# Gated recurrence inside the attention stage: the decays by products in place, in 18 blocks

### What is the reference?

```python
f = lb + (1.0 - lb) * jax.nn.sigmoid(fr)          # forget gate, per key channel
rk, rlogf = 1.0 - f, jnp.log(f)
...
b = jnp.cumsum(logf, axis=1)
diff = b[:, :, None] - b[:, None, :]
decay = jnp.exp(jnp.where(causal, diff, -jnp.inf))
scores = jnp.einsum('bthk,bshk,btshk->bths', q, k, decay)
o = einsum(scores, v) + jnp.einsum('bthk,bhkv->bthv', q * jnp.exp(b), S0)
S = jnp.exp(b_last)[..., None] * S0 + jnp.einsum('bshk,bshv->bhkv', k * jnp.exp(b_last[:, None] - b), v)
```

### What was edited?

The forget gates are no longer turned into logarithms and summed. Queries are first multiplied by their own forget gate. `totals` holds the product of the gates over runs of 2, 4, 8, ... tokens, each from two of the one before. The levels now run from the finest (6) to the coarsest (0): at each, queries `B[:, 0:4]` and keys `K` themselves enter TensorE; then `grow` multiplies, in place, the late half's queries by the total of the early half and the early half's keys by the total of the late half. After level 0 they are what chunk outputs and states need. A level is four steps of one head and one bank each, with the two banks in turn, and `grow` of a head pair stands ahead of the pair's copies into `Asc`. Levels stand in blocks 1 to 7, the chunks in 8 to 12, the sample states in 8 to 16, the squares and the output gate of the recurrence in 14 to 17, and the merge's first units come behind them; the loop has 18 steps. The 1 - f of the keys moves to ScalarE, ahead of the stage, where the logarithms were. The first chunk's state is a copy, its output leaves the empty state out.

```diff
-    STEPS = 20
-    rec = ["v_sample", "k_sample", ("diagonal", 0), ("diagonal", 1), ("v_turn", 3), ("v_turn", 4)]
-    rec += [("level", lev, hp) for lev in range(7) for hp in range(2)]
+    STEPS = 18
...
+    rec = [("diagonal", h) for h in range(4)] + [("tail", 7)]
+    for lev in range(6, -1, -1):
+        rec += [("level", lev, h) for h in range(4)]
+        rec += {6: [("tail", 6)], 5: [("tail", 5)], 4: [("tail", 4)], 3: [("tail", 3)], 2: [("v_turn", 3)],
+                1: [("v_turn", 4)], 0: ["v_sample", "k_sample"]}[lev]
...
+    LEVEL_OF = {1 + n: 6 - n for n in range(7)}
+    PE_AHEAD = {0: [("diagonal", 0), ("diagonal", 1)]}
+    PE_AMID = {0: [("diagonal", 2), ("diagonal", 3)]}
+    PE_BEHIND = {0: [("tail", 7)], 5: [("v_turn", 3)], 6: [("v_turn", 4)], 7: ["v_sample", "k_sample"]}
+    ACT_AHEAD, ACT_BEHIND = {}, {5: [("v_turn", 3)], 6: [("v_turn", 4)], 7: ["v_sample", "k_sample"]}
+    DVE_AHEAD = {0: [("diagonal", 0), ("diagonal", 1), ("forget_queries", 0)]}
+    DVE_BEHIND = {0: [("diagonal", 2), ("diagonal", 3), ("forget_queries", 1), ("tail", 7), "forget_tail", ("total", 1)],
+                  1: [("total", 2), ("total", 3)], 2: [("total", 4), "total_tail", ("total", 5)],
+                  3: [("total", 6), ("total", 7)]}
+    for n, lev in LEVEL_OF.items():
+        PE_AHEAD[n] = [("level", lev, 0), ("level", lev, 1)]
+        PE_AMID[n] = [("level", lev, 2), ("level", lev, 3)]
+        DVE_AHEAD[n] = [("grow", lev, 0), ("scores", lev, 0), ("scores", lev, 1)]
+        tail = [("tail", lev)] if lev >= 3 else []
+        PE_BEHIND[n] = tail + PE_BEHIND.get(n, [])
+        DVE_BEHIND[n] = [("grow", lev, 1), ("scores", lev, 2), ("scores", lev, 3)] + tail + DVE_BEHIND.get(n, [])
+        if tail:
+            DVE_BEHIND[n].append(("grow_tail", lev))
+    for c in range(5):
+        PE_AMID[8 + c] = [("decayed", c)]
+        PE_BEHIND[8 + c] = [("rec_out", c), ("state", c)]
+        ACT_BEHIND[8 + c] = [("decayed", c)]
+        ACT_AHEAD[9 + c] = [("rec_out", c)]
+        DVE_BEHIND[8 + c] = [("state", c)]
+    for h in range(4):
+        PE_BEHIND[8 + 2 * h] = PE_BEHIND.get(8 + 2 * h, []) + [("rank1", h)]
+        DVE_BEHIND[9 + 2 * h] = DVE_BEHIND.get(9 + 2 * h, []) + [("sample_state", h)]
+        if h < 3:
+            DVE_BEHIND[9 + 2 * h].append(("v_blk", h + 1))
+        ACT_BEHIND[14 + h] = [("rec_square", h)]
+        DVE_BEHIND[14 + h] = DVE_BEHIND.get(14 + h, []) + [("rec_gate", h)]
+    DVE_BEHIND[8] = [("v_blk", 0), ("state", 0)]
+    DVE_BEHIND[17].append("att_lo")
+    ACT_BEHIND[17] = ["att_hi"] + ACT_BEHIND[17]
+    SAMPLE_OF = {10: 0, 12: 1, 14: 2, 16: 3}
...
-        def rec_full(n):
-            return rec[n][0] in ("diagonal", "level")
         def rec_tile(name):
             n = REC[name]
-            return work[1][:, :] if rec_full(n) else work[1][:, 512 * (n % 2):512 * (n % 2) + 512]
+            return work[1][:, 512 * (n % 2):512 * (n % 2) + 512]
...
                 for h in range(4):
-                        wait_rec_filled(sync, L, ("level", 6, 1))
-                        wait(sync, "tail_filled", L, 5, 5)
+                        wait_unit(sync, L, UC + 15)
                         hold(sync)
                     else:
                         sync.wait_ge(S["s0_stored"], L * 64 + 16 * (h - 1))
                         hold(sync)
-                        wait(sync, "pv_filled", L, BLOCKS, 14 + h)
+                        wait(sync, "pv_filled", L, BLOCKS, 11 + 2 * (h - 2))
...
                 def rec_begin(name):
-                    if n >= 1 and (rec_full(n) or rec_full(n - 1)):
-                        wait_rec_drained(pe, L, rec[n - 1])
...
+                def level(lev, h):
+                    ps = rec_begin(("level", lev, h))
+                    if lev == 6:
+                        wait(pe, "q_ready", L, 2, h // 2 + 1)
+                    else:
+                        wait(pe, "grown", L, 28, 4 * (5 - lev) + 2 * (h // 2) + 2)
+                    for c in range(4):
+                        mm = pe.matmul(ps[:, c * P:(c + 1) * P], K[:, h, c * P:(c + 1) * P], B[:, h, c * P:(c + 1) * P],
                                        start=True, stop=True)
-                    rec_finish(mm, ("level", lev, hp))
...
                 # PE, behind the loop over the blocks
-                def att_unit(n):
-                    unit(UP + n, n % 2, 4, att_hl, 0, n % 2, OP // 2 + n // 2, first=needed(L))
-                att_unit(0)
-                late_sample(2)
-                att_unit(1)
-                rank1(3)
-                att_unit(2)
-                late_sample(3)
-                att_unit(3)
...
                 finish(mm, "rec_sums")
-                att_unit(4)
+                wait(pe, "att_hi", L, 4, 4)
+                wait(pe, "att_lo", L, 4, 4)
+                hold(pe)
+                def att_unit(n):
+                    unit(UP + n, n % 2, 4, att_hl, 0, n % 2, OP // 2 + n // 2, first=needed(L))
+                for n in range(3):
+                    att_unit(n)
                 for h0 in (0, 2):
...
-                            act.activation(log_f[:, h, :], B[:, 4 + h, 0:TP], ACT.Ln).then_inc(S["log_forget"], 1)
+                            act.activation(K[:, h, :], B[:, 4 + h, :], ACT.Identity, scale=-1.0, bias=C("ones")[:, 0:1])\
+                                .then_inc(S["keys"], 1)
...
-                def level_exp(lev, half):
-                    hs, w = HALVES[lev], (512 if HALVES[lev] >= 16 else TP)
-                    wait(act, "lev_diff", L, 14, 2 * lev + half + 1)
-                    at = X[lev % 3][:, :, 0:w].rearrange("p h (b c) -> p h b c", c=2 * hs)
-                    at = at[:, :, :, 0:hs] if half else at[:, :, :, hs:]
-                    act.activation(at, at, ACT.Exp).then_inc(S["lev_exp"], 1)
...
-                def level_diff(lev, half):
-                    xv, bv, qv, kv, hs, w = level_views(lev)
-                    if lev == 0 and half == 0:
-                        wait(vec, "decay_sum", L, 20, 20)
-                    mid = bv[:, :, :, hs - 1:hs].broadcast_to((P, 4, w // (2 * hs), hs))
-                    if half == 0:
-                        TT(xv[:, :, :, hs:], bv[:, :, :, hs:], mid, ALU.subtract).then_inc(S["lev_diff"], 1)
-                    else:
-                        TT(xv[:, :, :, 0:hs], mid, bv[:, :, :, 0:hs], ALU.subtract).then_inc(S["lev_diff"], 1)
-                def level_product(lev, half):
-                    xv, bv, qv, kv, hs, w = level_views(lev)
-                    wait(vec, "lev_exp", L, 14, 2 * lev + half + 1)
-                    if half == 0:
-                        TT(xv[:, :, :, hs:], xv[:, :, :, hs:], qv[:, :, :, hs:], ALU.mult).then_inc(S["lev_ready"], 1)
-                    else:
-                        TT(xv[:, :, :, 0:hs], xv[:, :, :, 0:hs], kv[:, :, :, 0:hs], ALU.mult).then_inc(S["lev_ready"], 1)
...
+                def forget_queries(hp):
+                    at = slice(2 * hp, 2 * hp + 2)
...
+                    TT(B[:, at, 0:512], B[:, at, 0:512], B[:, 4 + 2 * hp:6 + 2 * hp, 0:512], ALU.mult)\
+                        .then_inc(S["q_ready"], 1)
...
+                def totals_step(n):
+                    if n > 1:
+                        wait(vec, "totals_ready", L, 8, n - 1 if n < 5 else n)
+                    count = (512 >> n) + (16 >> n if n < 4 else 0)
+                    below = total(n - 1, 0, 2 * count).rearrange("p h (j e) -> p h j e", e=2)
+                    dst = total(n, 0, count) if n < 7 else last_decay[:, :, 0:4]
+                    TT(dst, below[:, :, :, 0], below[:, :, :, 1], ALU.mult).then_inc(S["totals_ready"], 1)
+                def total_tail():
+                    TT(last_decay[:, :, 4:5], total(3, 64, 65), total(3, 65, 66), ALU.mult).then_inc(S["totals_ready"], 1)
...
+                def grow_views(lev, heads, lo, hi):
+                    hs, n = HALVES[lev], HALVES.index(1) - lev
+                    runs = total(n, lo // hs, hi // hs)[:, heads, :].rearrange("p h (j e) -> p h j e", e=2)
+                    return [hs, (hi - lo) // (2 * hs), runs] + [a[:, heads, lo:hi].rearrange("p h (j c) -> p h j c", c=2 * hs)
+                                                               for a in (B[:, 0:4, :], K)]
+                def grow(lev, hp):
+                    hs, count, runs, queries, keys = grow_views(lev, slice(2 * hp, 2 * hp + 2), 0, 512)
+                    n = HALVES.index(1) - lev
+                    for h in (2 * hp, 2 * hp + 1):
+                        wait_rec_filled(vec, L, ("level", lev, h))
+                    if n and hp == 0:
+                        wait(vec, "totals_ready", L, 8, n if n < 5 else n + 1)
+                    TT(queries[:, :, :, hs:], queries[:, :, :, hs:], runs[:, :, :, 0:1].broadcast_to((P, 2, count, hs)), ALU.mult)\
+                        .then_inc(S["grown"], 1)
+                    TT(keys[:, :, :, 0:hs], keys[:, :, :, 0:hs], runs[:, :, :, 1:2].broadcast_to((P, 2, count, hs)), ALU.mult)\
```

(141 more changed lines are left out.)

202 lines of the change are left out of this document (62 added, 140 removed).

### What did one profiled run look like?

One profiled execution on the slowest core, in us unless ns is written; L12 is line 12 of the kernel. 1 busy time (PEld: TensorE's weight loads), 2 busy tenths in 40 slices (PEclk: granted clock), 3 DMA queues, 4 the chain that ended last, 5 costly groups with the idle time before them and its releaser, 6 DMA issues.

```text
span 2072.5 us, 39545 instructions
## 1 busy us (share of the span) xinstructions
PE 1962.2 (95%) x15332; PEld 1853.8 (89%) x15332; DVE 1177.9 (57%) x2152; ACT 772.6 (37%) x1207; POOL 755.9 (36%) x418
## 2 busy tenths in 40 slices
PE   6999999888899999999999999998889999999998
PEld 5888999776799999999998879997677899999998
DVE  4577788676466442145346787885755664412531
ACT  4344222466233333222433442234653344322222
POOL 2642357200144334434465223661001444444443
PEclk9999999889899999999999999997898999999999
DMA  6332245202323332332251323441033333233322
GB/s 167 96 85 69 72 115 174 81 2 84 114 87 92 91 88 77 99 91 74 82 160 44 93 61 82 144 144 60 1 103 97 103 92 91 83 92 99 92 77 85
DMA packets 310123, 188.80 MB, mean 91 GB/s; under 512 B 15992, under 2 KB 295768, under 8 KB 308976
## 3 DMA queue, kind: packets, MB, share of 16 engines
q1 hardware_dynamic: 300368, 160.31, 27.4%
q0 software_dynamic: 4224, 16.78, 2.4%
q10 hardware_dynamic: 5408, 10.03, 1.4%
HBM read 167.27 MB, written 17.97 MB: 89 GB/s over the span
## 4 chain that ended last, share of the span: by engine, by line
PE 78%; DVE 9%; issue 5%; ACT 4%; POOL 3%; DMA 1%; POOLq 0%; DVEq 0%; SPq 0%; ACTq 0%
PE acc L865 63%; PE work L1258 3%; PE work L824 2%; POOL w_lo L708 2%; PE work L1206 1%; POOL k_sel L775 1%; PE work L1007 1%; DVE std L1996 1%; PE work L1110 1%; PE acc L1174 1%; PE work L1293 1%; ACT pT L1796 1%; DVE sc L2197 1%; DVE mix L2650 1%; ACT w_hi L1466 1%
## 5 line engine op out<-in xcount | busy, mean ns | idle before, releaser
L708 POOL TENSOR_TENSOR w_lo<-raw,w_hi 128x1024 fp32r<-128x1024 f32 (+3 forms) x290 | 622.5, 2147 | 1195.3 <-ACT w_hi L1466 1190.6
L865 PE MATMUL acc<-normed,w_hi 128*128 128x268 f32 (+2 forms) x5568 | 946.3, 291 | 9.1 <-POOL w_lo L708 4.2
L865 PEld LDWEIGHTS acc<-normed,w_hi 128*128 128x128 f32 x5568 | 786.0, 191 | 35.0 <-issue 25.7
L1466 ACT ACTIVATE w_hi<-raw 128x1024 fp32r<-128x1024 f32 (+1 forms) x286 | 289.0, 1011 | 910.7 <-PE acc L865 910.7
L865 PE MATMUL acc<-normed,w_lo 128*128 128x268 f32 (+2 forms) x2784 | 579.8, 288 | 0.0
L865 PEld LDWEIGHTS acc<-normed,w_lo 128*128 128x128 f32 x2784 | 439.0, 190 | 0.1
L865 PE MATMUL acc<-hidden,w_hi 128*128 128x268 f32 (+1 forms) x1408 | 228.9, 285 | 0.0
L865 PEld LDWEIGHTS acc<-hidden,w_hi 128*128 128x128 f32 x1408 | 195.0, 188 | 0.0
L865 PE MATMUL acc<-hidden,w_lo 128*128 128x268 f32 (+1 forms) x704 | 142.9, 284 | 0.0
L2687 DVE TENSOR_TENSOR hidden<-act_f,hidden 128x536 f32 (+1 forms) x44 | 91.6, 2082 | 52.8 <-ACT hidden L1886 52.8
L2680 DVE TENSOR_TENSOR silu<-silu,rnorm 128x536 f32<-128x536 f32 (+1 forms) x44 | 83.5, 1898 | 59.2 <-ACT silu L1883 59.2
(11 more groups left out here) (350 smaller groups left out, 2733.8 us busy)
## 6 DMA issues: line engine op xcount, KB each, us to landing
raw<-in_w_in_dram SPq DMA_DIRECT2D x90, 512.0 KB, 3.9
raw<-in_w_gu_dram SPq DMA_DIRECT2D x88, 512.0 KB, 3.8
raw<-in_w_down_dram SPq DMA_DIRECT2D x32, 384.0 KB, 3.2
raw<-in_w_down_dram SPq DMA_DIRECT2D x32, 320.0 KB, 3.2
raw<-in_w_o_dram SPq DMA_DIRECT2D x16, 512.0 KB, 3.7
gate_scratch<-gate_out ACTq DMA_DIRECT2D x16, 268.0 KB, 3.5
normed<-gate_scratch SPq DMA_DIRECT2D x2, 2144.0 KB, 9.5
gate_scratch<-gate_out ACTq DMA_DIRECT2D x16, 260.0 KB, 2.9
```

What stands on the lines that cost most here:

```text
L708: pool.tensor_tensor(w_lo[s][:, 0:kt, :], raw[slot][:, 0:kt, :], w_hi[s][:, 0:kt, :].bitcast(f32), ALU.subtract).then_inc(lo_done, 1)
L865: mm = pe.matmul(acc[o][:, half, 0:count], w[s][:, k, :], mov[:, part, k0 + k, t0:t0 + count], start=start and n == 0, stop=stop and n == ...
L1466: act.activation(w_hi[slot % 2][:, 0:kt, :], raw[slot][:, 0:kt, :], ACT.Copy).then_inc(hi_done, 1)
```

### How long did it take before?

| what | value |
|---|---|
| profiled execution, its own time / its span | 2075.49 us / 2072.5 us |
| granted TensorE clock, mean of the span | 0.968 |
| busy over the span: PE, PEld, DVE, ACT, POOL | 95%, 89%, 57%, 37%, 36% |
| first attention block of layer 0, first VectorE operation (mask and maximum, L2576) | 398.12 us |
| first diagonal product on TensorE (L1248) | 408.23 us |
| first and last level product (L1258) of layer 0 on TensorE | 427.8 us, 497.6 us |
| chain of waits from 400 to 600 us, by line | PE L1258 16.3%; PE L865 15.5%; issue 7.4%; PE L1206 6.4% |
| ACT exponentials of the levels (L1706), layer 0 | 15.4 us in 14, 1102 ns each |
| DVE scans (L2438), layer 0 | 5.8 us in 20 |
| one mask-and-maximum operation on DVE (L2576), width 128 / 256 / 384 / 512 | 0.29 / 0.42 / 0.55 / 0.69 us |

### What was expected?

No engine was taken as full; latencies between TensorE, VectorE and ScalarE set the beat, afterwards a ring through two banks. 5 us before the merge and 12 behind it make 17 a layer, 35 in all: 2037 us, 2013 to 2061.

### What happened to the run time?

The edit cost 1.2% of the run time.

The changed kernel takes 2099.05 us, the median of three runs (2097.35 to 2100.19), against 2071.74 us before: ratio 1.0121, 95% interval 1.009 to 1.0151. It is slower by 27 us. The profiled execution has a span of 2096.0 us (before 2072.5), so the traces differ by 23.5 us.

The account below looks back on a forecast made before the run.

Parts of the forecast that it names:

- Chunk blocks 8 to 12 take about 7 us each: In the attention stage of each layer, behind the levels: each of these five blocks takes about 7 us.
- The ring of a level: In the levels: a pair's products wait for the last pair's copies, these for growth; about 8 us a level.
- an estimate of 0.65: In the levels: each of four half-size VectorE products that replace operations of 1.24 us takes 0.65 us.
- Blocks 13 to 17: In the attention stage, between the chunk blocks and the first merge unit: about 29 us together.
- it goes on with 534: First merge unit of layer 0: starts near 534 us instead of 538.99, only 5 us sooner.
- Behind the first merge unit: Sample products and a rank-one update leave the units, root and reciprocal go under three units: 12 us a layer gained.
- The rival named in the prediction: In the levels: the ring takes 11 us instead of 8, with a lower clock: 2079 us; slower had chance 0.08.

Follow-up runs that it names:

- the filler: The changed kernel with 20 products of constants, results unused, on TensorE at the end of blocks 9 and 11: 2089.16 us, ratio 1.0087.

### Why was the prediction wrong?

**Forecast: faster by 35 us, 2037 us, in 2013 to 2061; measured 2099 us.** The main cause of the outcome is the order of VectorE's queue in the chunk blocks. With VectorE's mask and maximum of block n+2 (the attention's scores) taken ahead of the recurrence's chunk and sample steps, and nothing else changed, the kernel took 2065.5 us: 34 us less by the medians, 30 by the ratios to the kernel before, and no longer slower than that (ratio 0.9974). It removes the whole loss against the kernel before, but not the whole error of the forecast, which the points below share out.

**The step that failed: "Chunk blocks 8 to 12 take about 7 us each".** The prediction gives no working for it and no term for one engine waiting for another in these blocks. Measured from score product to score product, these five blocks took 60 us in the changed kernel (473.5 to 533.9), and 43.5 us with the masks ahead (471.3 to 514.8). Before the change the same chunk steps stood where hardly any score product was still to come. In the changed kernel they stand amid the attention. There VectorE waits for the last TensorE product of block n (state), then works off 4.5 us of state, sample state and the values for the next rank-one update, and TensorE waits for the mask behind these before the first product of block n+1. TensorE stood for 5.7 and 6.0 us behind blocks 9 and 11, where the sample steps are, and at most 0.7 us behind the other chunk blocks, 12.7 us a layer in all. With the masks ahead TensorE is busy 40.9 of the 43.5 us, so the five blocks still take more than the 35 forecast: the TensorE work of such a block was taken too small (in block 10 chunk output, state, sample product and rank-one update alone are 6.8 us: 1.95 + 1.9 + 1.0 + 1.98).

**The clock was not in the sum.** From 475 to 568 us the granted clock is 0.75 on average against 0.90 before, a mix of stretches at 2.4 GHz (1.00) and at 1.2 GHz (0.50); the rank-one update takes 3.62 instead of 1.98 us in one block, the last two blocks' transposes 1.94 instead of 1.09 us. Behind a stop it is low because of the stop: with 20 products of constants put into each of the two stops, the clock from 515 to 525 us rose from 0.67 to 1.00, and the kernel took 2089.2 us (intervals overlap). The Trainium skill, in the page "TensorE: Matmul & The Clock Gate", section "Part 1: The HAM clock gate", says that the clock is halved or full by how busy TensorE has recently been; the traces agree as to this stop (0.67 against 1.00). The rest is open. With the masks ahead the clock still fell at 508.8 us, with no gap over 0.4 us on TensorE from 490 us on. With the sample products widened from 1 to 128 columns on top of that, the kernel went from 2065.5 to 2056.6 us, but in layer 0 the slow stretch only began later and the first merge unit came no sooner.

**The ring of a level: the right mechanism, 9 us too small.** A level was priced as growth, copies and products of one head pair after the other, through two banks. Forecast was about 8 us for a level and 66 us for block 0 and seven levels. The starts of the coarse levels are 8.0 to 8.1 us apart (450.67, 458.81 and 466.91 us for the first growth product), those of the three finest 9.3 to 10.8 us: in two of them a pair of copies takes 1.28 instead of 0.75 us, totals and tails come on top, and the clock from 425 to 445 us is 0.83; levels end near 474 us, 75 us behind the first mask instead of 66. VectorE's work shrank as forecast (a growth product 0.69 us against an estimate of 0.65).

**Blocks 13 to 17: 34 us instead of 29.** 34.4 us from the first score product of block 15 (taken at the start of block 13) to the first merge unit, in the changed kernel and with the masks ahead alike; much of it runs at the lower clock, with a stop of 2.3 us as ScalarE waits 5.1 us in front of its first square for the last rank-one update. Moving squares and gate behind the last block gave 3.8 us more, with overlapping intervals.

**The sum of these terms.** The forecast's own terms make 398 + 66 + 35 + 29 = 528 us for the first merge unit of layer 0, but it goes on with 534, and what the six us are it does not say. Measured from the first mask the three parts took 75, 60 and 34 us, 169 in all instead of 130: 9 us too much in the levels, 25 in the chunk blocks, 5 behind them. With the masks ahead the chunk blocks come down to 43.5 us and the first merge unit to 152.2 us, which is still 11 us later than before the change (140.8). The levels did end earlier, 75 instead of 99 us behind the first mask, and the blocks behind them take all of that back and more.

**Behind the first merge unit: right.** Forecast were 12 us back, as sample products and a rank-one update leave the units and the reciprocal goes beside them (it stands at 569.09 us, the first unit at 568.25). From the first merge unit to the first mix (the first VectorE product of the merge's second half) it is 33.0 instead of 46.0 us in layer 0, and 32.4 instead of 45.4 us in layer 1.

**Overlooked: the way into the second stage.** From the first mix of layer 0 to the second stage is 7.7 us shorter. The change also spreads the selected values' products (four columns each) over two projection units in groups of 8 passes (matmuls of the trace) instead of one unit in groups of 16. In layer 1 three of the four groups of 16 came at the lower clock and took 2.12 to 3.41 us each; the groups of 8 take 0.95 to 1.05 us. The windows, of the kernel before and of the changed one, both up to the second stage's start:

```profile
1380.00:1426.00 46.00, 44.64 (x322) 43.58 (x321) 27.78 (x69) 16.22 (x22) 13.18 (x8) 0.85 0.17 56
```

```profile
1396.00:1434.00 38.00, 38.00 (x321) 37.03 (x319) 27.11 (x63) 14.53 (x20) 10.12 (x5) 1.00 0.22 71
```

The same number of passes takes 8 us less. That the spreading is the cause was not tested by itself. It matters for the reading of the best order, too. With the masks ahead this way is 831.3 us, 9.2 us shorter than before, while the two attention stages, from first mask to first mix, are only 1.4 and 0.9 us shorter (185.4 us each, against 186.8 and 186.3). So most of what that kernel has ahead of the kernel before, 12.2 us by the spans of the two traces, comes from outside the stage that the change was made for.

**The rival named in the prediction**, a level ring of 11 us instead of 8 that brings the kernel to 2079 us, had the side right and the place wrong: only the finest levels came near 11 us, and the larger loss lies in the blocks behind them.

### What carries over to other kernels?

Each engine here works off its own queue in order. When a chain of steps is moved into a software pipeline, ask for each engine what stands behind the step that waits last, and who needs it: here a mask of 1 us behind a wait and 4.5 us of other work stopped the engine that everything hangs on. Work that closes a loop between blocks should be queued as soon as its input is ready, ahead of steps that wait for the end of the same block. A price per block holds for the order it was read in: in the new one TensorE was busy 46 of the 60 us of five blocks, and 12.7 of the other 14 us were waits for the mask.

### What did the runs show of the hardware?

- Behind a stop of 6 us TensorE ran at the lower clock: the score product took 1.19 us instead of 0.66, and with useless work in two such stops a layer the clock behind the second was 1.00 instead of 0.67. The medians fell from 2099.05 to 2089.16 us, with overlapping intervals, so what the useless work is worth is not settled.
- TensorE's clock can fall with hardly any idle time ahead. With the masks ahead it fell at 508.8 us behind 16 passes of one column and 14 of sixteen, with no gap over 0.4 us from 490 us on. With the filler it fell at 499 us behind 16 passes of one column, with no gap over 0.3 us since 493.2 us. The cause is open.
- Passes of one column cost nearly as much as passes of 128 at full clock (1.95 against 2.05 us for 16), and with the wide ones the kernel took 2056.59 us instead of 2065.47, ratios 0.9916 and 0.9974.
